# Values of the last 64 keys: both parts of the tokens side by side as weight columns

### What does this kernel compute?

```python
h = rmsnorm(x, norm_pre_w)
dq, dk, dv, ... = split(h @ w_in)
# dilated attention, 12 heads of 64, for each query over the keys behind it
p = exp(logits - max(logits))
o = (p @ v) / sum(p)
...
x = x + rmsnorm((mix * silu(gate)) @ w_out, norm_post_w)
```

### Which lines change?

Before `dv0`, ScalarE copies the low parts of tokens 640 to 703 into the place of the high parts of tokens 704 to 767 (`last_twins`). The sixth block of weights then holds 64 high and 64 low columns of the same keys. Its first matmul (high weights) gives high x high in rows 0 to 63 and low x high in rows 64 to 127; a second one with the 64 high columns alone gives high x low in rows 0 to 63. The two halves of the block are scaled with the same factors (`twin_inv`), and the attention weights of these keys stand twice: a second exponential of the same 64 columns takes the place of the zeros.

```diff
+TWIN = KEYS - (KB - 1) * P
...
@@ scalar, evac "dv"; vector likewise
-                                                  ACT.Copy, scale=inv[:, 2 + b:3 + b])
+                                                  ACT.Copy, scale=inv[:, 2 + b:3 + b] if b < KB - 1 else twin_inv)
...
@@ scalar, attention
+                        if kind == "dil":
+
+                            act.activation(sc[:, hd, KEYS:KB * P], sc[:, hd, KEYS - TWIN:KEYS], ACT.Exp, bias=amax[:, hd:hd + 1], scale=-1.0).then_inc(twin_exp, 1)
+                            act.wait_ge(twin_exp, n - N_MEM + 1)
                         act.activation(sc[:, hd, 0:w], src, ACT.Exp, bias=amax[:, hd:hd + 1], scale=-1.0,
                                        accum_out=aden[:, hd:hd + 1]).then_inc(exps, 1)
+
+            def last_twins():
+
+                act.wait_ge(unit_used, END["dk0"])
+                act.activation(hTa_hi[:, :, KEYS:TOK_A], r32(hTa_lo[:, :, KEYS - TWIN:KEYS]), ACT.Copy).then_inc(twins_set, 1)
...
@@ scalar, walk of the units
+                if u == FIRST["m3"]:
+                    last_twins()
...
@@ vector, norms
+                for r in range(0, P, TWIN):
+                    dve.tensor_copy(twin_inv[r:r + TWIN, :], inv[0:TWIN, KB + 1:KB + 2])
...
@@ vector, attention and walk of the units
-                            carry(sc_set, 1)
...
-                        dve.wait_ge(g_mixed, 1)
-                        dve.memset(sc[:, :, KEYS:KB * P], 0.0).then_inc(sc_set, 1)
...
@@ tensor, products "dv"
+                        if b == KB - 1:
+
+                            pe.wait_ge(twins_set, 1)
+                            if not final:
+                                pe.matmul(out_, thi, whi, start=False, stop=False)
+                            mm = pe.matmul(out_[0:TWIN], thi[:, 0:TWIN], wlo, start=False, stop=False)
+                            return pe.matmul(out_, thi, whi, start=False, stop=True) if final else mm
                         pe.matmul(out_, thi, whi, start=first and b % 2 == 0, stop=False)
                         pe.matmul(out_, thi, wlo, start=False, stop=False)
-                        mm = pe.matmul(out_, tlo, whi, start=False, stop=final and b % 2 == 1)
-                    return mm
+                        pe.matmul(out_, tlo, whi, start=False, stop=final and b % 2 == 1)
```

More of the change, by code:

```diff
@@ L430, in build @@
         amax, aden, arden = (small[:, 60 + 2 * i:62 + 2 * i] for i in range(3))
-        yst, inv2 = small[:, 66:70], small[:, 70:78]
+        yst, inv2, twin_inv = small[:, 66:70], small[:, 70:78], small[:, 79:80]
         ps = ctx.enter_context(nc.psum_tensor("ps", [P, 8, 512], F32))
@@ L467, in build @@
         tab_landed = sems("tab_landed0", "tab_landed1")
-        tab_ready, sc_set, carried = sems("tab_ready", "sc_set", "carried")
+        tab_ready, twins_set, twin_exp, carried = sems("tab_ready", "twins_set", "twin_exp", "carried")
         m_turned, m_hi, m_lo, y_copied, y_sq, y_sum, y_var, y_root, y_inv, y_out, out_stored = sems(
@@ L1155, in evac @@
                             last = dve.scalar_tensor_tensor(v[:, :, DH:2 * DH], ps[:, bank, b % 2 * 256:(b % 2 + 1) * 256].rearrange("p (h c) -> p h c", c=DH),
-                                                            inv[:, 2 + b:3 + b], r32(v[:, :, 0:DH]), ALU.mult, ALU.subtract)
+                                                            inv[:, 2 + b:3 + b] if b < KB - 1 else twin_inv, r32(v[:, :, 0:DH]), ALU.mult, ALU.subtract)
                         if i < 2:
@@ L1374, in _ @@
                         gla_norm()
-                    if name == "dv2" and k == 0:
-                        dve.wait_ge(g_mixed, 1)
-                        dve.memset(sc[:, :, KEYS:KB * P], 0.0).then_inc(sc_set, 1)
                     if att_step(u, k):
```

### What does the profiler show before the change?

One profiled execution on the slowest core, in us unless ns is written; L12 is line 12 of the kernel. 1 busy time (PEld: TensorE's weight loads), 2 busy tenths in 40 slices (PEclk: granted clock), 3 DMA queues, 4 the chain that ended last, 5 costly groups with the idle time before them and its releaser, 6 DMA issues.

```text
span 662.8 us, 10624 instructions; the slowest of 8 cores (659.6 to 662.8 us)
## 1 busy us (share of the span) xinstructions
PE 640.7 (97%) x3902; PEld 570.6 (86%) x3902; DVE 281.8 (43%) x480; ACT 355.6 (54%) x678; POOL 389.1 (59%) x332
## 2 busy tenths in 40 slices
PE   7999999999989999999999999999999999999993
PEld 6888988888978888888999899999979999999672
DVE  3898545454792111112411312311234243342786
ACT  6788255764953444444543745546473334343674
POOL 1342427647665666666456666567676586666682
PEclk7999999999999999999999999999999999999997
DMA  8998433544455777777766757646577343456682
GB/s 245 262 247 247 140 109 97 168 118 114 114 166 149 191 192 199 205 199 204 186 162 186 186 161 207 174 137 171 190 176 173 111 128 94 152 140 207 211 250 64
DMA packets 65879, 113.20 MB, mean 171 GB/s; under 512 B 12087, under 2 KB 18423, under 8 KB 65828
## 3 DMA queue, kind: packets, MB, share of 16 engines
q1 hardware_dynamic: 62704, 106.10, 57.6%
q0 software_dynamic: 2000, 4.79, 2.8%
q10 hardware_dynamic: 1124, 1.63, 0.9%
HBM read 111.39 MB, written 6.99 MB: 179 GB/s over the span
## 4 chain that ended last, share of the span: by engine, by line
PE 84%; DVE 6%; ACT 4%; DMA 2%; issue 2%; POOL 1%; ACTq 0%; DVEq 0%
PE ps L1535 28%; PE ps L1483 5%; PE ps L1484 5%; PE ps L1485 5%; PE ps L1463 5%; PE ps L1466 4%; PE ps L1469 4%; PE ps L1439 4%; PE ps L1437 4%; PE ps L1438 4%; ACT w_hi L715 2%; PE ps L1598 2%; PE ps L1666 1%; DVE at_lo L1292 1%; PE ps L1657 1%
## 5 line engine op out<-in xcount | busy, mean ns | idle before, releaser
L638 POOL TENSOR_TENSOR w_lo<-w_raw,w_hi 128x512 fp32r<-128x512 f32 x236 | 312.1, 1344 | 199.4 <-ACT w_hi L715 197.7
L715 ACT ACTIVATE w_hi<-w_raw 128x512 fp32r<-128x512 f32 (+1 forms) x314 | 188.0, 622 | 143.7 <-PE ps L1485 44.0
L1535 PE MATMUL ps<-hTa_hi,w_hi 128*128 128x352 f32 (+1 forms) x352 | 93.6, 347 | 4.2 <-ACT hTb_hi L724 2.8
L1032 DVE TENSOR_TENSOR w_lo<-w_raw,w_hi 128x512 fp32r<-128x512 f32 x62 | 55.6, 902 | 80.7 <-ACT w_hi L715 80.5
L1535 PE MATMUL ps<-hTa_lo,w_hi 128*128 128x352 f32 (+1 forms) x352 | 88.1, 331 | 0.0
L1483 PE MATMUL ps<-w_hi,hTa_hi 128*128 128x256 f32 x288 | 81.7, 284 | 0.6 <-POOL w_lo L638 0.5
L1484 PE MATMUL ps<-w_lo,hTa_hi 128*128 128x256 f32 x288 | 80.5, 279 | 0.0
L1485 PE MATMUL ps<-w_hi,hTa_lo 128*128 128x256 f32 x288 | 80.4, 279 | 0.0
L1535 PE MATMUL ps<-hTa_hi,w_lo 128*128 128x352 f32 (+1 forms) x320 | 79.9, 331 | 0.0
L1535 PEld LDWEIGHTS ps<-hTa_hi,w_hi 128*128 128x128 f32 x352 | 58.2, 191 | 9.9 <-ACT hTb_hi L724 3.2
L1535 PEld LDWEIGHTS ps<-hTa_lo,w_hi 128*128 128x128 f32 x352 | 58.5, 190 | 0.0
(11 more groups left out here) (254 smaller groups left out, 1225.4 us busy)
## 6 DMA issues: line engine op xcount, KB each, us to landing
w_raw<-in_w_units SPq DMA_DIRECT2D x274, 256.0 KB, 4.0
w_raw<-in_x_units SPq DMA_DIRECT2D x32, 256.0 KB, 3.5
xta<-in_x_t SPq DMA_DIRECT2D x15, 384.0 KB, 5.4
bias_tables<-bias_rows SPq DMA_DIRECT2D x24, 160.0 KB, 4.2
over_v<-in_w_units SPq DMA_DIRECT2D x14, 256.0 KB, 4.1
w_raw<-in_w_units SPq DMA_DIRECT2D x16, 192.0 KB, 5.0
tab<-bias_tables POOLq DMA_DIRECT2D x12, 256.0 KB, 3.8
xtb<-in_x_t SPq DMA_DIRECT2D x16, 128.0 KB, 6.1
```

Source lines behind the costliest of these rows:

```text
L638: pool.tensor_tensor(low(u), raw(u), r32(w_hi[:, u % PARTS, :]), ALU.subtract).then_inc(lo_pool, 1)
L715: act.activation(dst[:, 0:n], src[:, 0:n], ACT.Copy).then_inc(hi_done, 1)
L1535: mm = pe.matmul(out_, wt, (thi, tlo)[part], start=first and n == 0 and opens, stop=final and n == len(passes) - 1 and closes)
```

### How long did it take before?

| | before |
|---|---|
| median of 3 runs | 664.11 us (663.49 to 664.47) |
| profiled execution, its own time / its span in the trace | 664.57 / 662.8 us |
| TensorE matmul busy | 640.7 us (97%), 3902 matmuls |
| weight loads busy | 570.6 us (86%) |
| ScalarE, VectorE, GpSimd busy | 355.6, 281.8, 389.1 us |
| `dv` matmuls L1483, L1484, L1485 | 288 each, 81.7, 80.5 and 80.4 us busy |
| idle time of TensorE before L1483 | 0.6 us in all |
| exponential over 704 keys, ScalarE L929 | x12, 881 ns (median) |
| window 325 to 340 us: TensorE busy, granted clock | 14.88 us of 15.00, 1.00 |
| window 385 to 479 us: TensorE busy, granted clock | 94.0 us of 94.0, 1.00 |

### What happened to the run time?

The kernel needs nearly the same time, 0.35% less.

The changed kernel takes 661.88 us (median of 8 runs, 661.14 to 663.59) against 664.53 us for the kernel before (median of 8 in the same comparison). The ratio is 0.9965, with a 95% interval of 0.9951 to 0.998: it is faster, by 2.65 us or 0.35%. I had called 677 us likeliest; counted without any loss at the narrow matmuls the sum was 664.1 - 5.7 + 0.3 = 658.7 us, the other side. One run of the kernel before, of 693 us, was disturbed; such runs are left out of every ratio here.

The account below looks back on a forecast made before the run. The prediction took TensorE to bound the kernel where the change acts: 664.1 us, less 5.7 for 48 removed matmuls, plus 18.5 for changes of weight shape, gave 677 us, range 657.5 to 680.

Parts of the forecast that it names:

- the other side: Value sections: no loss at the narrow matmuls, 664.1 - 5.7 + 0.3 = 658.7 us; chance of a faster kernel 0.38.
- TensorE bounds the value sections: Value section, 325 to 479 us: matmuls follow without a gap, so removing 48 at 0.118 us takes 5.7 us off the path.
- Columns behave as rows do: Value sections: 48 matmuls loading 64 weight columns between 128-column neighbours lose 0.35 to 0.40 us each, 17 to 19 us.
- 12 exponentials, ScalarE has room: One added 64-column exponential in each of 12 heads, ScalarE busy for 54% of the span: at most 0.3 us.

### Why was the prediction wrong?

The direction was wrong: it forecast 677 us as likeliest, the kernel takes 661.88 us against 664.53 (ratio 0.9965, 0.9951 to 0.998). The two large causes of the measured outcome are these. The 48 matmuls taken out of the value sections are worth 5.66 us: with their removal alone the kernel took 659.58 us against 664.47, and the time from the first value matmul to the first key matmul fell from 157.31 to 151.65 us. And the second exponentials of ScalarE give about half of that back, all of it behind the last key matmul: with them alone the kernel took 666.84 us, 2.4 us more than before.

- "TensorE bounds the value sections, 48 matmuls at 0.118 us are 5.7 us": right, 5.66 us was measured. That it agrees to 0.04 us is in part chance: 28 of the 48 stood in 14 long units of 36 matmuls, and these units became 3.75 us shorter, 0.134 us for each, since some of them also ran at a quicker pace; the other 20 gave 0.096 us each (worked out from the traces, median core).
- "Columns behave as rows do, a round trip to 64 weight columns costs 0.35 to 0.40 us, 18.5 us in all": this step failed, and it decided the forecast. It carried a cost seen where weights of 64 rows follow weights of 128 over to weights of 64 columns, for which the trace of before had no row. (Its only other narrow weights are four of 33 rows and 12 columns, 26 to 37 us from the start.) In the trace after, starts stay 0.11 to 0.12 us apart into and out of 44 of the 48 matmuls with 64 weight columns (the narrow ones). The other four stand ahead of a memory head's logits with 64 weight rows, 0.21 us from start to start, as at that change of rows in the trace of before (382.69 to 382.90 us), where the weights ahead of it have 128 columns. With all 48 made 128 columns wide the value sections took 146.5 us instead of 147.4, so their price is 0.9 us in all, 0.02 us each. The step's terms do not add up as written either: the losses that it read, 0.20 us on leaving and 0.11 us on entering, are 0.31 us, and with the 0.1 us that it only estimated they are 0.41 us, not 0.35 to 0.40; from 382.69 to 382.90 us the trace of before has 0.09 us more than 0.12 ahead of the first 64-row matmul. So no run shows the term of 18.5 us, a loss at each round trip to 64 columns; the runs show 0.9 us in its place. What TensorE does in the time lost at a change of rows no run shows either.
- "12 exponentials, ScalarE has room, at most 0.3 us": too small, and by a way that it did not look for. In the key sections the exponentials cost nothing, 128.95 us with and without them. The last head's stands behind the last key matmul and lies on the path there: ScalarE's next high part of the weights comes 0.37 us later, and TensorE's wait for GpSimd grows from 0.5 to 0.9 us, 0.35 us in all. The rest is indirect. In the program of before, ScalarE stands still for 0.29 us at its copy of the last keys; with the exponentials in its program it does not. GpSimd, which waits for ScalarE, then starts a subtraction 0.2 us ahead of VectorE's gate product instead of 0.1 us behind it; the product takes 1.38 us instead of 0.28, and TensorE waits 2.0 us for VectorE's next low part instead of 0.9. With a useless ScalarE copy added at this place of the changed kernel, the 0.28 us and the 0.9 us came back, the time from the last key matmul to the last output matmul fell by 0.77 us, and the kernel took 660.38 us.
- The other side, nothing lost at the narrow matmuls, 658.7 us: right in kind, but for the 0.9 us. It was 3.2 us too low, since it counted nothing for the pace of TensorE beside narrow matmuls and at most 0.3 us for the exponentials. That the measured time lies within the stated range says nothing for the forecast mechanism.

The account on cores where the clock did not fall, from the stage medians: 5.66 us gained by the matmuls, 0.99 us lost between the first value and the first key matmul with the narrow matmuls in it, 1.12 us lost behind the last key matmul, of which 0.77 us is the meeting of VectorE and GpSimd, and 0.35 us the last head's second exponential. That leaves 3.55 us, where 2.65 us was measured. One part of the difference is the clock. Behind the 2.0 us wait the granted clock fell for some microseconds on 3 of 8 cores (on core 4 from 1.00 of full speed between 600 and 612 us to 0.50 between 614.5 and 617.0 us). Core 4, windows in us, with busy time of TensorE, its loads, VectorE, ScalarE and GpSimd, then the granted clock, DMA share and GB/s:

```profile
600.00:612.00 12.00, 11.58 (x69) 10.12 (x67) 5.78 (x11) 5.91 (x12) 10.58 (x9) 1.00 0.48 116
612.00:620.00 8.00, 6.20 (x21) 4.46 (x22) 4.85 (x7) 2.73 (x6) 3.66 (x3) 0.79 0.59 197
```

Core 6 of the same run, which waited 2.0 us too, kept it:

```profile
612.00:620.00 8.00, 6.78 (x30) 5.06 (x31) 5.07 (x9) 4.10 (x10) 3.52 (x3) 1.00 0.74 229
```

On core 4 the time from the last key matmul to the last output matmul is 41.98 us, on core 6 it is 40.38: the fall costs 1.6 us. The metric is the slowest core, and in the profiled execution that was core 4, with 659.4 us. How much of the missing 0.9 us is the clock's no run shows by itself, since the slowest core before, with 662.8 us, was above the median core too (152.9 us against 152.1 in the value sections, 129.7 against 128.95 in the key sections). A clock below full at this place was on 0 of 8 cores before and 0 of 8 with the matmuls alone, where TensorE waits 0.9 us. It was on 3 of 8 after, 4 of 8 with the exponentials alone and 6 of 8 with the wide matmul, where TensorE waits 2.0 us on all cores but one (1.8 us, no fall). With the added copy it was on one core of 8, the one that had another wait of 2.2 us. So the fall stands behind a wait of 2.0 us or more on 14 of 24 cores, and on none of the 24 with shorter waits; the two go together, but each kernel's cores are from one execution, and what lowers the clock no run shows.

What stays open is why ScalarE stands still for 0.29 us in the program of before. What the copy waits for, VectorE's first norm, ends 0.53 us after its start in every one of these kernels; the copy starts at 0.91 us before and at 0.62 us after. The profile's row shows 0.22 us of idle time there and names a TensorE matmul, for which the copy does not wait in the program. The standstill is at the same instruction in the kernel before and in the one with the matmuls alone, whose ScalarE programs are the same, and at it in none of the others. So it goes with ScalarE's program (0.89 to 0.91 us in these two, 0.62 us in the changed kernel and in those with the exponentials alone and the wide matmul); what makes it no run shows. Open is also why the narrow matmuls go with TensorE's slower pace.

### What carries over to other kernels?

The cost read here at a change of weight rows, 0.20 us on leaving 64 rows, did not hold for a change of weight columns, 0.02 us for each matmul of 64 columns: ask whether a row of the trace has that very shape, and where none has, give the gain by plain counting more weight than the feared cost. An engine that is half idle can still be on the path where its next result is awaited (ScalarE, busy for 54% of the span, and 0.35 us on the path for the last head's second exponential): look at each place where the added instruction stands, and not at the engine's share. Here ScalarE's copy 0.29 us earlier put GpSimd's subtraction ahead of VectorE's product instead of behind it, the product took 1.38 us instead of 0.28, and a wait of TensorE grew by 1.1 us, nearly four times the shift; look where instructions of these two engines start within 0.2 us of each other, behind the change as well as in it. When a gain comes out at half its size, compare the two traces stretch by stretch at fixed TensorE instructions; the stretch with the same work and another length has the missing time.

### What did the runs show of the hardware that was not expected?

- In these traces TensorE runs the same dense stream of 256-column fp32r matmuls in the long units mostly at one of two paces, at a granted clock of 1.00: 113.3 and 117.7 ns a start, nearly always constant over a whole unit of 34 or 36 matmuls (a few units lie between or above, 116.6 to 121.1 ns). In five successive units early in the value sections all 16 cores of the two kernels with a narrow matmul ran at 117.7 ns; all 8 with the wide one at 113.3 ns, and so did nearly all units of the kernel with the matmuls alone (38 of 40) and 6 of 8 cores before. These units alone are 0.75 us. The slower pace needs no narrow matmul: the other two cores before had it in these units too and took 152.9 us for the value sections instead of 152.1. What chooses the pace is not shown.
- A weight load of 64 columns is listed with 0.13 us beside 0.19 us for 128, and gives no time back in a stream of 256-column matmuls (starts stay 0.11 to 0.12 us apart).
- A VectorE product of 128 elements a partition took 1.38 us when it started 0.20 us behind a GpSimd subtraction (1.37 us at 0.18 us behind it with the exponentials alone), and 0.28 us when it started 0.10 or 0.11 us ahead of one.
